# First Fourier stage ahead of the projection, more load buffers early, and VectorE's long items held back

### What does this kernel compute?

```
h    = rmsnorm(x) * ln_w;  proj = h @ w_in             # 1024 -> 2304
q, k, v, g_a, u_f, g_f = split(proj)                   # 512, 128, 128, 512, 512, 512
q, k = rope(rmsnorm per head), 8 query heads on 2 key heads of 64
y_attn = softmax(q k^T / 8) v * silu(g_a)              # every token sees every token
mixed  = real(fft2(u_f over (sequence, 128 channels), ortho))   # 4 groups of 128 channels
y_four = (mixed @ w_f + b_f) * silu(g_f)
y      = rmsnorm(x + concat(y_attn, y_four) @ w_out) * final_norm
```

### What was edited?

- **Sample tiles.** `kv`, `u` and `y1` of a sample tile are replaced by `kg`: 8 matmuls that take the scaled, untransposed tile `hb` as weights and 32 columns of `fm` as the moving side, so the first Fourier stage is done on the 1024 channels of h; then the 8 `kv` matmuls into the other half of the same bank. VectorE copies the keys, the values and the 128 x 256 Fourier result (into `gtb`). Four tiles fill `gtb`, and `u4` projects them with 8 matmuls of 512 columns. `hb` has three buffers in place of two.
- **First pass.** `h` of T + 2 and `st` of T + 3 stand at the front of a tile's items; `kt` comes two pairs later than its `kn` in place of one; the first two x loads go ahead of the constants; eight more load buffers lie in the space of the sample's keys and values, which nothing uses yet; query and gate items of the first chunk move from T = 26 to 31 to T = 18 to 23, and weights 16 to 19 (the gate `gf`) into the pass. The small norm and bias tables come contiguous, three of them on a semaphore of their own (`late_in`).
- **First groups.** Nine groups stand among the first items of the sample's tiles, and each waits only for the key and value tiles that it reads.
- **Order in prompt chunks.** `qn` of the second query tile moves behind `fo`; then `beside_long` takes the listed items (`FLOAT`, mostly VectorE's without a bank) out of the list and puts one back after parts 0, 2 and 4 of each use of eight matmuls, or earlier where an item that needs it comes up.

```diff
-        it += parts("kv", T)
-        if T + 3 < hi:
-            it.append(("sa", T + 3))
-        it += parts("u", T)[:4]
...
+        if is_p(T):
+            it += parts("kv", T) + more + parts("u", T)
+        else:
+            it += parts("kg", T) + more
+            if T % 4 == 0 and T > lo:
+                it += parts("u4", (T - lo) // 4 - 1)
...
-    add(nxt, ("tg", "ga", N), ("qn", N + 1))
+    add(nxt, ("tg", "ga", N))
     add(True, ("fo", C, 1))
+    add(nxt, ("qn", N + 1))
...
+EARLY = {32: [0, 1, 2, 3], 33: [4, 5, 6, 7, 8]}
+NEEDED_BY = {"h": "tr", "kn": "kt", "qn": "qt", "eg": "fo"}
+FLOAT = ("sa", "st", "h", "kq", "kn", "qq", "qn", "os", "of", "eg")
+def beside_long(xs):
+    out, held = [], []
+    for x in xs:
+        if x[0] in FLOAT:
+            held.append(x)
+            continue
+        need = [n for n, y in enumerate(held) if NEEDED_BY.get(y[0]) == x[0]
+                and (y[1:] == x[1:] if y[0] != "h" else y[1] == x[1]) or y[0] == "eg" and x[0] == "fo" and y[2:] == x[1:]]
+        if need:
+            out += held[:need[-1] + 1]
+            held = held[need[-1] + 1:]
+        out.append(x)
+        if PARTS.get(x[0]) == 8 and x[-1] in SLOTS and held:
+            out.append(held.pop(0))
+    return out + held
+SLOTS = (0, 2, 4)
...
-        m = merge(window(C), sides[C]) if C < NC_P else window(C)
+        m = beside_long(merge(window(C), sides[C])) if C < NC_P else window(C)
...
-NX = 4
-PLAN, XSLOT, XBEFORE = place_loads(make_plan(), NX)
+NX, NX_EARLY = 4, 8
+PLAN, XSLOT, XBEFORE = place_loads(make_plan(), NX, NX_EARLY)
...
+            elif k == "kg":
+                T, part = x[1:]
+                ps = use(x)
+                if part == 0:
+                    for kc in range(8):
+                        ins = e.matmul(ps[:, 256 + kc * 32:256 + (kc + 1) * 32], hb[T % 3][:, kc * 128:(kc + 1) * 128],
+                                       fm[:, 128:160], start=(kc == 0), stop=True, skip_group_check=True)
...
+            elif k == "u4":
+                n, kc = x[1:]
+                if kc == 0:
+                    e.wait_ge(S["gt"], 4 * n + 4)
+                ins = e.matmul(use(x), gtb[n % 2][:, kc, :], wu[:, kc, :], start=(kc == 0), stop=(kc == 7))
...
+                e.tensor_copy(gtb[n % 2][:, :, 32 * j:32 * (j + 1)],
+                              ps[:, 256:512].rearrange("p (a b) -> p a b", a=8)).then_inc(S["gt"], 1)
...
+                if loads == 2:
+                    constants()
```

More of the change, by code:

```diff
@@ L145, in pass1 @@
             it.append(("rk", K))
+        if is_p(T) and T + 3 < hi:
+            it += [("sa", T + 3), ("st", T + 3)]
+        if T + 2 < hi:
+            it.append(("h", T + 2))
         if T + 1 < hi:
@@ L149, in pass1 @@
             it.append(("kn", K - 1))
-        it += parts("kv", T)
-        if T + 3 < hi:
-            it.append(("sa", T + 3))
-        it += parts("u", T)[:4]
-        if T + 3 < hi:
-            it.append(("st", T + 3))
[L156 to L161, removed]
+        more = [("sa", T + 3)] if T + 3 < hi and not is_p(T) else []
+        if is_p(T):
[4 more added lines that the diff above has]
+                it += parts("u4", (T - lo) // 4 - 1)
+        if T + 3 < hi and not is_p(T):
+            it.append(("st", T + 3))
+        if T % 2 == 0 and T - lo >= 4:
+            it.append(("kt", K - 2))
+        if is_p(T) and T > lo:
             it.append(("y1", T - 1))
@@ L166, in pass1 @@
     K = (hi - 1) // 2
-    last = [("y1", hi - 1), ("kn", K), ("kt", K)]
+    last = [("y1", hi - 1)] if is_p(lo) else parts("u4", (hi - lo) // 4 - 1)
+    last = [("kn", K), ("kt", K - 1)] + last + [("kt", K)]
     return first, its, last
@@ L306, in make_plan, with place_loads @@
     return plan
-def place_loads(plan, slots):
+def place_loads(plan, slots, early):
     first, last = {}, {}
@@ L323, in place_loads @@
             last["r", x[1]] = n
-    free = [(-1, s) for s in range(slots)]
-    holder = [None] * slots
+    end = last["x", NP - 1]
+    free = [(-1, s) for s in range(slots + early)]
+    holder = [None] * (slots + early)
     at, slot, before = {}, {}, {}
@@ L328, in place_loads @@
         free.sort()
-        pos, s = free.pop(0)
+        ok = [f for f in free if f[1] < slots or last[key] <= end]
+        pos, s = ok[0]
+        free.remove(ok[0])
         assert pos < first[key], (key, pos, first[key])
@@ L390, in freed @@
         return "vx", use[1] + 1
+    if k == "kg":
+        return "gt", use[1] - NP + 1
     if k == "u":
         return "ue", use[1] + 1
+    if k == "u4":
+        return "z", use[1] + 1
     if k == "y1":
@@ L492, in build @@
     rkt = [get((2, 64), F32) for _ in range(2)]
-    ub = [get((512,), BF16) for _ in range(2)]
+    gtb = [get((8, 128), BF16) for _ in range(2)]
+    ub = [gtb[0].rearrange("p a b -> p (a b)")[:, 512 * i:512 * (i + 1)] for i in range(2)]
     yb = [get((512,), BF16) for _ in range(2)]
@@ L956, in dve @@
                     e.wait_ge(S["om"], 4 * (C - 1))
+                elif C == 1 and f == 0:
+                    e.wait_ge(S["st"], NP)
                 for gg in range(2):
@@ L1027, in pool @@
                 T = x[1]
+                if T == NP + 4:
+                    e.wait_ge(S["h"], NP)
+                    e.wait_ge(S["wc"], 16)
+                    e.memset(vx[1][:, :, :, 64:65], 1.0).then_inc(S["vones"], 1)
                 s = stt_[T % 4]
```

194 lines of the change are left out of this document (111 added, 83 removed).

### What does the profiler show before the change?

How to read it: one execution, slowest core, us unless ns; L and a number is a source line. 1 busy time by engine, 2 the same in 40 slices (tenths; PEclk the granted TensorE clock), 3 DMA queues, 4 the chain that set the end, 5 groups by cost and what they waited for, 6 DMA issues and landing times.

```text
span 2690.8 us, 83282 instructions; the slowest of 8 cores (2681.1 to 2690.8 us)
## 1 busy us (share of the span) xinstructions
PE 2366.0 (88%) x30160; PEld 1237.5 (46%) x30160; DVE 1199.7 (45%) x2920; ACT 2113.7 (79%) x2337; POOL 631.8 (23%) x1065
## 2 busy tenths in 40 slices
PE   4777989988988998898989889899999999999987
PEld 2444444444444444444444444445544545445453
DVE  3555565556546655555565555131222222131213
ACT  2546877767777776677767777999999999999996
POOL 2671232223223322322232222020111101020100
PEclk8998999999999999999999999999999999999999
DMA  6755122221111112111211221110101010101100
GB/s 197 232 191 161 56 80 63 73 76 59 61 61 60 60 60 76 60 60 57 70 48 64 69 67 36 34 41 12 42 10 50 18 34 18 34 19 33 41 2 33
DMA packets 83382, 169.45 MB, mean 63 GB/s; under 512 B 17584, under 2 KB 37808, under 8 KB 82992
## 3 DMA queue, kind: packets, MB, share of 16 engines
q1 hardware_dynamic: 82992, 164.12, 18.8%
HBM read 120.05 MB, written 44.04 MB: 61 GB/s over the span
## 4 chain that ended last, share of the span: by engine, by line
PE 54%; ACT 23%; issue 9%; DVE 8%; POOL 3%; DMA 1%; DVEq 1%; ACTq 0%; SPq 0%; POOLq 0%
ACT arena L731 22%; PE psum L588 16%; PE psum L566 16%; PE psum L714 5%; PE psum L628 4%; PE psum L666 3%; PE psum L652 3%; PE psum L677 2%; PE psum L623 2%; PE psum L687 1%; DVE arena L841 1%; PE psum L613 1%; DVE arena L912 1%; DVE arena L930 1%; POOL arena L1041 1%
## 5 line engine op out<-in xcount | busy, mean ns | idle before, releaser
L731 ACT ACTIVATE arena<-psum 128x1024 bf16<-128x1024 f32 x2048 | 1985.8, 1054 | 390.0 <-PE psum L566 358.3
L566 PE MATMUL psum<-arena 64*128 64x256 bf16 x8192 | 830.3, 280 | 110.4 <-ACT arena L731 98.6
L588 PE MATMUL psum<-arena 128*128 128x65 bf16 x16384 | 894.1, 198 | 0.7 <-ACT arena L731 0.7
L588 PEld LDWEIGHTS psum<-arena 128*128 128x128 bf16 x16384 | 639.2, 99 | 453.7 <-issue 453.7
L566 PEld LDWEIGHTS psum<-arena 64*128 64x128 bf16 x8192 | 258.5, 95 | 629.3 <-issue 608.8
L714 PE MATMUL psum<-arena 128*128 128x512 bf16 x768 | 249.3, 387 | 2.6 <-DVE arena L880 1.9
L974 DVE TENSOR_TENSOR arena<-psum,arena 128x512 f32<-128x512 f32 x96 | 66.4, 691 | 395.3 <-PE psum L714 395.3
L930 DVE COPY arena<-psum 128x512 f32<-128x512 f32 x96 | 66.3, 691 | 371.2 <-PE psum L677 259.8
L628 PE MATMUL psum<-arena 128*128 128x512 bf16 x768 | 210.2, 382 | 4.4 <-DVE arena L857 4.4
L1005 POOL TENSOR_TENSOR arena<-arena 128x128 f32<-128x128 f32 (+1 forms) x96 | 63.4, 661 | 419.6 <-DVE arena L912 308.4
L1054 POOL TENSOR_SCALAR arena<-arena 128x8 f32<-128x8 f32 x48 | 10.7, 224 | 627.1 <-DVE arena L906 625.8
(11 more groups left out here) (84 smaller groups left out, 2241.3 us busy)
## 6 DMA issues: line engine op xcount, KB each, us to landing
arena<-xs SPq DMA_DIRECT2D x80, 512.0 KB, 3.7
arena<-xp SPq DMA_DIRECT2D x64, 512.0 KB, 4.0
yp<-arena SPq DMA_DIRECT2D x32, 512.0 KB, 2.7
hts<-arena SPq DMA_DIRECT2D x48, 256.0 KB, 3.5
arena<-hts SPq DMA_DIRECT2D x24, 512.0 KB, 3.7
arena<-w_in SPq DMA_DIRECT2D x32, 256.0 KB, 4.0
yo<-arena SPq DMA_DIRECT2D x16, 512.0 KB, 2.7
arena<-mt SPq DMA_DIRECT2D x24, 256.0 KB, 4.4
```

The lines of the kernel that those rows point to most:

```text
L566: ins = e.matmul(bank(b)[:, o:o + 256], kT[jb][64 * ab:64 * ab + 64, kt * 128:(kt + 1) * 128], qT[C % 2][64 * ab:64 * ab + 64, hp, :], sta ...
L588: ins = e.matmul(acc(H, t, ab), pT[i % 3][:, o:o + 128], vx[jb][:, kt, ab, :], start=(kt == 0 and t == 0 and ab == 0), stop=(kt == nkt(C) ...
L731: e.activation(pT[i % 3][:, 0:512 * len(g)], bank(S_BASE[i % 2], len(g)), AF.Exp, scale=0.125).then_inc(S["ex"], 1)
```

### How fast was the old version?

| | us |
|---|---|
| median of the 2 runs shown | 2775.29 (2699.2 to 2851.38) |
| the profiled execution | 2692.41 |
| its span, slowest core (of 2681.1 to 2690.8) | 2690.8 |

### Did it help?

The edit saved 6.6% of the run time.

The changed kernel takes 2519.55 us (median of 11 runs, 2516.21 to 2659.98) against 2697.89 for the kernel before (10 runs beside them): ratio 0.934, interval 0.9323 to 0.9357. The forecast of 2540 is 20 us off, and its range holds the time; two of its terms are wrong by more than that, in opposite directions.

The account below looks back on a forecast made before the run. The prediction took no engine to bound the first pass, PE the prompt chunks and ACT the last stage; 2692 - 49 (pass) - 83 (sample tiles) - 18 (waits) = 2542, say 2540 us, range 2500 to 2590.

Parts of the forecast that it names:

- Start of the pass: First pass over the prompt: the first tile's copy comes at 24 us in place of 38.
- Pace of the pass: First pass: DMA at 270 GB/s sets it, first exponential at 155 us in place of 203.8, -49 us (bounds -68 and -29).
- Sample tiles on PE: Prompt chunks: 1.25 us less PE work in each of 64 sample tiles, -83 us at clock 0.96 (bounds -101 and -72).
- The weight loads: Sample tiles: eight 32-column matmuls with their 128-column weight loads take 0.27 us on PE, bounds 0 and 0.44.
- Waits: Prompt chunks: 98 us of PE's waits go, new ones of 58 and 22 come, net -18 us (bounds -98 and +62).
- The second `qt`: End of each prompt chunk: PE waits 3.6 us for the second query tile's rope, sixteen times, 58 us.
- short bank uses: Prompt chunks: at two places only a short transposition parts two uses of one bank; new waits of 1.4 us, sixteen times, 22.
- rival (e): Prompt chunks: a pause at a chunk's border drops PE's granted clock to 0.85 for the stage, 2721 us; chance 0.03.
- Rival (a): First pass: twelve loads in flight delay the stores, pass at 239 GB/s, first exponential at 175, time 2560 us; chance 0.14.
- (b): Prompt chunks: long items still meet short bank uses and waits grow by the upper bound, 2622 us, 2600 halfway; chance 0.12.
- (d): Prompt chunks: the holding back fails, gone and new waits cancel, 164 us of waits again, 2560 us; chance 0.04.
- Rival (c): Prompt chunks: new waits are hidden, VectorE reaching `qn` before PE's first group is through, about 2470 us; chance 0.10.

### Why was the prediction right in sum, by its own steps?

- **Start of the pass**: forecast 24 us, measured 25 to 33 over the cores traced. On core 0, one of the latest, a single DMA issue took 5.61 us where I had priced 0.49.
- **Pace of the pass: the step that failed.** I forecast -49 us and measured -18 to -20, outside the bounds of -68 and -29. I took the bytes at the rate of the next stretch, as if they could flow evenly to the end. They ran at 298 GB/s up to 100 us, above my rate, but into tiles that were waiting (the store behind ten loads) and before the block of query tiles, whose 35 us from tile 20 to tile 25 no transfer sets: the DMA engines were busy 0.62 of the time from 100 to 160, and spreading the block, or moving weight loads to later tiles, brought the first exponential under 1 us sooner. My price for that block, 6.9 us of PE, left out POOL's ropes and roots. My lower price of 3.26 us a tile left out `kt` and the chain; the steady pace is 4.0. The mark that I had set, over 180 us, was passed.
- **Sample tiles on PE: right mechanism, wrong size.** -83 forecast; undoing it costs 132 to 136 us, above my bound of 101. Part of that I had put under the waits (bank uses that vanish, half of 70.3 us). I priced a part of `u` at 0.216 us from the first pass. But the earlier trace rows shows three of them in 0.74 us beside scores and values, 0.247 each; I had used the 0.09 of switching in the term for `qt` only. In the trace of the run with the old tiles `u` takes 2.01 us of TensorE's time and `y1` 0.35, where I took 1.73 and 0.22. In the changed kernel 0.50 comes for a tile's share of `u4` and 0.245 for the 32-column matmuls: 1.62 us a tile and 103 in all. The rest is waits that the old tiles bring: 8.5 us a chunk without `kg`, 6.6 with it, 31 in all.
- **The weight loads**: 0.27 us taken for eight, measured 0.20 to 0.245. The rule of the Trainium skill that I had weighed (TensorE: Matmul & The Clock Gate, section LDWEIGHTS) would have made it 0.86, as an estimate from that page; the trace disagrees. The Trainium skill's floor of about 25 ns from one matmul's start to the next (the same page, section "Wait — 56ns, not 53.3ns?") agrees: 0.20 us for eight.
- **Waits.** The second `qt`: 58 forecast, 58.6 measured, sixteen times, and nearly by the steps forecast: at the border shown `qn` begins 1.36 us after the first `qt` in place of 0.8, of which 0.37 is a root on POOL that I had not counted, and TensorE arrives 0.4 us later than I took. The copy of `fo` went as said, and so did `h` behind the first chunk. Exponentials: 32 forecast to stay, 12.8 measured. For the short bank uses I took 22: the waits for copies at `out`, `gf` and `tr` make 13.0 + 9.5 + 3.7 + 4.5 = 31 us, part of which stood there before. The net was -41 in place of -18.
- **The clock, rival (e)**: the fall that it named is there at every chunk's border, 0.50 for 6.1 us at the one shown, but it ends before the next work starts, and the stage kept its 0.96. Such falls stand in the kernel before too, at most borders. What they cost in time no run shows alone.
- **Rival (a)**, 175 us and 2560: its mechanism is part of the answer, since loads in flight did delay the stores; with four early buffers the first exponential comes 7.6 us sooner. The pass was slower still because of the block behind. **Rivals (b) and (d)**: the waits neither grew nor cancelled, 123 us against 164. **Rival (c)**: the waits were not hidden; even without the wait for the rope the time stayed, because of the pause beside it, which no step of mine had.

So the sum was right because a pass 30 us too fast in the forecast met chunks 57 us too slow. That two errors of this size nearly cancel is luck.

### What carries over to other kernels?

Where two engines pause at the same place, taking away either pause shows little (0.7 and 0.1 us of 4.2 here): look for every in-order queue that stands still in the same microseconds (here TensorE at a rope and ScalarE at a tanh) and take them away together before giving up on the place. An item moved earlier must take its producer along, or the wait moves to a queue with more work behind it. And price an operation from rows of the stage in which it will run: the same matmul took 0.216 us in one stage and 0.247 in the other.

### What did the runs show of the hardware?

- A pause of TensorE of 3.5 us at a chunk's end was followed by 6.1 us at a granted clock of 0.50, one of 2.5 us by about 5 us; without them the clock of the chunks behind the first was 1.00 in place of 0.97 to 0.98.
- More loads in flight can be slower: a store of 256 KB issued behind ten loads of 512 KB landed after 18.1 us, and with fewer loads ahead the kernel was 9 us faster.
- POOL's power for the root takes 1.65 us on 128x8 elements, over twice one rope operation of 128x256 (0.74).
